# Scaling the probability rows of a hybrid attention layer on VectorE instead of GpSimd

### Which function is being tuned?

```python
def nsa_attention(q, kc, vc, ks, vs, kw, vw, gates, slopes, ...):
    ...
    p_cmp = jax.nn.softmax(jnp.where(c_valid, sc, NEG_INF), -1) * has_block
    o_cmp = jnp.einsum('bgrsc,bcgd->bsgrd', p_cmp.astype(v_cmp.dtype), v_cmp)
    ...
    o_slc = selected_attention(q, ks, vs, sel, slopes)
    o_win = banded_attention(q.reshape(B, S, G * R, dh), kw, vw, slopes, NSA_WINDOW)
    g = jax.nn.sigmoid(gates.astype(jnp.float32)).astype(q.dtype).reshape(B, S, G, R, 3)
    return g[..., 0:1] * o_cmp + g[..., 1:2] * o_slc + g[..., 2:3] * o_win

def hybrid_mixer(u, ...):
    ...
    o_a = nsa_attention(...)
    o_b = banded_attention(..., sinks)              # window of 128 keys, no branch gate
    y_a = o_a.reshape(B, S, NSA_Q) @ w_branch_a
    y_b = o_b.reshape(B, S, SWA_Q) @ w_branch_b
    merged = jax.nn.sigmoid(gate_a) * y_a + jax.nn.sigmoid(gate_b) * y_b
    return merged @ w_out
# around it: h = layer_norm(alpha*h + mixer); h = layer_norm(alpha*h + relu(h @ w_up)**2 @ w_down)
```

### What does the change do?

The instruction that multiplies a row by the reciprocal of its sum and by its gate is issued by VectorE, with the same operands. GpSimd's loop over the rows is gone. The scheduler takes `scale` as work of VectorE, ranked behind the reciprocal and ahead of the maxima, with new estimated durations, so the order on all engines is worked out anew.

```diff
-            "scale": [0.18 * len(u["row"]) + n / 1000 for (u, _), n in zip(PARTS, keys)],
+            "scale": [0.1 * len(u["row"]) + n / 1900 for (u, _), n in zip(PARTS, keys)],
...
-               "dve": ("out", "o_low", "gelu_cube", "gelu_end", "cmp_low", "kw_low", "low", "sums", "maxima", "ks_low",
-                       "split_low"), "pool": ("scale",)}
+               "dve": ("out", "o_low", "gelu_cube", "gelu_end", "cmp_low", "kw_low", "low", "sums", "scale", "maxima", "ks_low",
+                       "split_low")}
...
-        pool.wait_ge(gate_fixed, 1)
-        pool.wait_ge(gate_ready, 1)
-        def scale(u, r):
-            pool.wait_ge(scale_ready, u["part0"] + r + 1)
-            for i, (what, _, keys, at) in enumerate(u["row"]):
...
-                pool.tensor_scalar(row, row, row_s[:, c:c + 1],
-                                   1.0 if what == "swa" else gate[:, column:column + 1],
-                                   ALU.mult, ALU.mult).then_inc(probs_ready, 1)
-
-        for _, n in ORDER["pool"]:
-            scale(*PARTS[n])
...
+        def scale(u, r):
+            dve.wait_ge(gate_fixed, 1)
+            dve.wait_ge(scale_ready, u["part0"] + r + 1)
+            for i, (what, _, keys, at) in enumerate(u["row"]):
+                row = probs(u)[:, r, at:at + keys]
+                c = u["seg0"] + r * len(u["row"]) + i
+                column = BRANCHES * (R * u["g"] + r) + {"cmp": 0, "slc": 1, "win": 2, "swa": 0}[what]
+                dve.tensor_scalar(row, row, row_s[:, c:c + 1],
+                                  1.0 if what == "swa" else gate[:, column:column + 1],
+                                  ALU.mult, ALU.mult).then_inc(probs_ready, 1)
...
+            elif kind == "scale":
+                scale(*PARTS[n])
```

More of the change, by code:

```diff
@@ L665, in _ @@
                            fill=MASKED, base=0, channel_multiplier=-1).then_inc(t_win_ready, 1)
-        pool.wait_ge(gate_fixed, 1)
-        pool.wait_ge(gate_ready, 1)
-        def scale(u, r):
-            pool.wait_ge(scale_ready, u["part0"] + r + 1)
-            for i, (what, _, keys, at) in enumerate(u["row"]):
-                row = probs(u)[:, r, at:at + keys]
-                c = u["seg0"] + r * len(u["row"]) + i
-                column = BRANCHES * (R * u["g"] + r) + {"cmp": 0, "slc": 1, "win": 2, "swa": 0}[what]
-                pool.tensor_scalar(row, row, row_s[:, c:c + 1],
-                                   1.0 if what == "swa" else gate[:, column:column + 1],
-                                   ALU.mult, ALU.mult).then_inc(probs_ready, 1)
-        for _, n in ORDER["pool"]:
-            scale(*PARTS[n])
     @block.scalar
```

### Where does the old version spend its time?

How to read it: one execution, slowest core, us unless ns; L and a number is a source line. 1 busy time by engine, 2 the same in 40 slices (tenths; PEclk the granted TensorE clock), 3 DMA queues, 4 the chain that set the end, 5 groups by cost and what they waited for, 6 DMA issues and landing times.

```text
span 313.7 us, 4397 instructions; the slowest of 8 cores (312.0 to 313.7 us)
## 1 busy us (share of the span) xinstructions
PE 293.2 (93%) x1581; PEld 246.0 (78%) x1581; DVE 260.8 (83%) x380; ACT 223.0 (71%) x340; POOL 61.3 (20%) x63
## 2 busy tenths in 40 slices
PE   7899975999999999999999999987999999999991
PEld 3688844999998887788887786765788888888891
DVE  2478999477986979999997999998999889889486
ACT  3565992195777698989689995925969779779430
POOL 4003297017011410793353000000000000000000
PEclk9999999899999999999999999997999999999997
DMA  7999798022794068403038999999999999999001
GB/s 140 313 326 334 247 294 258 7 67 73 217 330 187 0 181 297 195 0 136 0 134 262 252 361 336 338 337 335 337 345 332 345 341 334 337 338 338 28 2 67
DMA packets 12134, 71.39 MB, mean 228 GB/s; under 512 B 1424, under 2 KB 1696, under 8 KB 4944
## 3 DMA queue, kind: packets, MB, share of 16 engines
q1 hardware_dynamic: 11808, 70.36, 67.8%
q0 software_dynamic: 304, 0.74, 1.0%
HBM read 70.57 MB, written 0.52 MB: 227 GB/s over the span
## 4 chain that ended last, share of the span: by engine, by line
PE 68%; DVE 21%; DMA 5%; issue 2%; ACT 2%; POOL 1%; SPq 0%; DVEq 0%
PE ps L1246 50%; DVE w_lo L941 12%; PE ps L1435 4%; PE ps L1287 4%; PE ps L1422 4%; PE ps L1407 4%; DMA w_raw<-w_q 3%; DMA x_raw<-x_t 2%; DVE pt_lo L1077 1%; PE ps L1616 1%; DVE k_slc L949 1%; DVE kcs L995 1%; DVE kcs L994 1%; ACT k_slc L706 1%; DVE stats L1174 1%
## 5 line engine op out<-in xcount | busy, mean ns | idle before, releaser
L941 DVE TENSOR_TENSOR w_lo<-w_raw,w_hi 128x1024 fp32r<-128x1024 f32 (+3 forms) x130 | 149.3, 1196 | 12.3 <-ACT w_hi L699 11.6
L699 ACT ACTIVATE w_hi<-w_raw 128x1024 fp32r<-128x1024 f32 (+3 forms) x130 | 120.9, 986 | 10.1 <-DMA w_raw<-w_q 3.0
L1246 PE MATMUL ps<-w_hi,turned_hi 128*128 128x512 f32 (+1 forms) x88 | 33.4, 394 | 2.7 <-DVE w_lo L941 2.5
L1246 PE MATMUL ps<-w_lo,turned_hi 128*128 128x512 f32 (+1 forms) x88 | 32.1, 380 | 0.0
L1246 PE MATMUL ps<-w_hi,turned_lo 128*128 128x512 f32 (+1 forms) x88 | 32.0, 378 | 0.0
L1077 DVE TENSOR_TENSOR pt_lo<-ps,pt_hi 128x512 fp32r<-128x512 f32 (+1 forms) x32 | 21.2, 684 | 3.6 <-ACT pt_hi L805 3.4
L1246 PEld LDWEIGHTS ps<-w_hi,turned_hi 128*128 128x128 f32 x88 | 16.6, 192 | 7.0 <-issue 3.0
L1246 PE MATMUL ps<-w_hi,u_hi 128*128 128x256 f32 (+1 forms) x96 | 21.7, 321 | 0.2 <-DVE u_lo L1215 0.2
L1246 PE MATMUL ps<-w_lo,u_hi 128*128 128x256 f32 (+1 forms) x96 | 21.5, 319 | 0.0
L1246 PE MATMUL ps<-w_hi,u_lo 128*128 128x256 f32 (+1 forms) x96 | 21.5, 318 | 0.0
L1246 PE MATMUL ps<-w_hi,xh 128*128 128x256 f32 (+3 forms) x56 | 19.1, 341 | 2.4 <-DVE w_lo L941 2.4
(11 more groups left out here) (200 smaller groups left out, 651.3 us busy)
## 6 DMA issues: line engine op xcount, KB each, us to landing
w_raw<-w_up SPq DMA_DIRECT2D x16, 1024.0 KB, 22.4
w_raw<-w_down SPq DMA_DIRECT2D x16, 1024.0 KB, 23.5
w_raw<-w_gate SPq DMA_DIRECT2D x8, 1024.0 KB, 7.3
w_raw<-w_q SPq DMA_DIRECT2D x4, 1024.0 KB, 8.4
w_raw<-w_cmp_w SPq DMA_DIRECT2D x4, 1024.0 KB, 6.4
w_raw<-w_branch SPq DMA_DIRECT2D x4, 1024.0 KB, 5.7
w_raw<-w_out SPq DMA_DIRECT2D x4, 1024.0 KB, 13.7
x_raw<-x_t SPq DMA_DIRECT2D x7, 512.0 KB, 12.2
```

The costliest lines, as they stand in the source:

```text
L699: act.activation(hi_of(n)[:, tiles], unit(w_raw, RAW_SLOT, n)[:, tiles], ACT.Copy).then_inc(w_hi_ready, 1)
L941: dve.tensor_tensor(lo_of(n)[:, tiles], unit(w_raw, RAW_SLOT, n)[:, tiles], hi_of(n)[:, tiles], ALU.subtract).then_inc(w_lo_ready, 1)
L1246: done = pe.matmul(to, stat, moving[columns], start=first and n == 0, stop=last and n == 2)
```

### How fast was the old version?

| | |
|---|---|
| time before, median of 3 runs | 317.73 us (316.69 to 327.22) |
| the profiled execution, its own time | 315.61 us |
| its span on the slowest core (all: 312.0 to 313.7) | 313.7 us |
| TensorE matmul busy | 293.2 us (93%) |
| VectorE busy | 260.8 us (83%) |
| ScalarE busy | 223.0 us (71%) |
| GpSimd busy | 61.3 us (20%) |
| chain that ended last | PE 68%, DVE 21%, DMA 5%, issue 2%, ACT 2%, POOL 1% |

### What did the forecast say?

TensorE and VectorE were taken as both full from 130 to 170 us; 8.3 us of added scaling against 3.7 us of room, less the 1.78 us GpSimd wait, gave about 3 us more: 320.7 us, between 316.3 and 325.3 us.

### What happened to the run time?

New time over old: 1.0798, so slower.

The changed kernel takes 341.3 us (median of 341.06 to 343.9) against 318.49 us for the kernel before (median of 316.69 to 327.22): 22.8 us more by the medians. Some executions run longer with the cores of one die at a lower clock (one in four of the kernel before, 327.22 us, which its median includes; one in four of the run with the late pieces alone, 350.26 us; three in four of the first experiment, 339.2 to 342.9 us), and the ratios leave them out. By that ratio the changed kernel takes 1.0798 times as long (95% interval 1.0761 to 1.0834), some 25 us more. The forecast was 320.7 us.

A forecast was written before the change was run, and what follows sets the result against it.

The forecast's parts named there:

- one named link: Load queue: branch weights load only after the last row maximum (7.8 us wait), which now queues behind scaling on VectorE.
- the long rows: Scaling on VectorE of eight rows of 1,024 at 0.67 us and eight of 640 + 64 at 0.49 + 0.21 us.
- earlier gaps: Before the 40 us stretch, where VectorE has room: about four long rows, 2.7 us, fall there, as do the 128-key rows.
- idle time of the stretch: From 130 to 170 us VectorE has about 3.7 us to spare, most after 160 us, against some 8.3 us added.
- a wait of 1.78 us for GpSimd: One GpSimd scaling step on the critical chain, ahead of the last block's turning; it shrinks because rows are scaled sooner.
- the way to a faster kernel: Scheduler moves weight splits into VectorE's earlier gaps, hiding the added work; quicker rows save the GpSimd wait: about 316 us.
- Loads carry the delay to the end: After attention: the delay of about 3 us should reach the kernel's end in full, through the loads of branch weights.
- TensorE had nothing to win from quicker rows: From 130 to 170 us TensorE is busy 39.5 of 40 us, so a shorter chain per row cannot bring much.
- the prediction's estimate: Straight line through VectorE's 208 ns for 64 elements and 428 ns for 512: about 0.67 us for 1,024.

The follow-up runs named there:

- the run with the late pieces alone: Kernel before with only pieces, branch products, weight splits, gate outputs and last attention output in the changed kernel's places: 344.27 us, 1.0849 times the kernel before.
- the first experiment: Changed kernel with every engine in the written order of the kernel before, each scaling right behind its reciprocal on VectorE: 331.3 us against 317.0 us.

### Why was the prediction wrong?

It forecast about 3 us more, and the change cost 23 us by the medians (25 us by the ratio). Two things were missed, and one named link was wrong.

**The main cause: the loads for the rest of the kernel start some 20 us later, and they have little slack.** The scheduler charges VectorE for the scaling and, with fewer gaps left for them, writes 16 of the 32 gate pieces (quarters of the products with the gate weights) and their weight splits behind attention. Weight buffers come free only as those pieces are done, so the queue waits up to 32.3 us on TensorE and the DMA engines stand nearly idle (share 0.09 from 125 to 180 us, where the kernel before has 0.44). Behind attention the DMA engines are at a share of 0.99 and 331 GB/s from 168 to 288 us in the kernel before, and 0.99 and 333 GB/s from 190 to 312 us in the changed one: the same stream, about 22 to 24 us later, and the span is 25.9 us longer. Three runs show it. With GpSimd scaling as before and the changed kernel's order alone, the kernel took 336.9 us against 317.0. With GpSimd scaling and nothing but the pieces, the splits and what hangs on them moved to their late places, it took 344.3 us. With the order of the kernel before on every computing engine and only the loads held back until attention ended, it took 333.2 us against 317.2. Where the changed kernel loaded the output weights first, the wait for them went away, the wait for the next weights took its place, and 341.3 us became only 339.2: it is the stream as a whole that is late. In all seven kernels that ran (before, changed and five variants) the end came 136 to 141 us after the moment when 38 MB were still to be loaded.

How the loss divides between the late loads and TensorE's own late work is not shown, since no run had the pieces late and the loads on time. From 180 us to the end TensorE was busy for 135.7 us in the changed kernel against 122.3 before, and idle for 23.9 us against 11.4. The late pieces are some 11 us of that work (an estimate: 16 pieces of 0.7 us, as one takes in the chain). The late loads alone, without this work, cost 16 us.

**The estimate of the scaling was near, the estimate of the room for it was not.** The prediction put the long rows at 11.0 us, and they took 13.6; it then let 2.7 us of that fall into earlier gaps and 3.7 us into idle time of the stretch, and took off a wait of 1.78 us for GpSimd, which left 3. With VectorE scaling and every engine in the order of the kernel before, the kernel took 331.3 us against 317.0: nothing was hidden. The idle time was real, but most of it lay behind the work that would have had to use it. In the kernel before, from the timeline (start, duration, engine, operation, idle before it):

```profile
165.56 0.17 DVE L1072 RECIPROCAL row_s<-row_l 128x2 f32<-128x2 f32 x1
...
168.90 1.29 DVE L1077 TENSOR_TENSOR pt_lo<-ps,pt_hi 128x512 fp32r<-128x512 f32 x2 [2.06 <-ACT pt_hi L805]
```

The last reciprocal is at 165.6 us, and the largest gap, 2.06 of the 3.7 us, ends at 168.9. From 130 to 160 us VectorE had about 1 us free in 30. So full, it passed on all that it was given: with the scaling on it, in the order of the kernel before, the last row maximum came at 176.4 us instead of 163.0, and attention ended 14.1 us later.

**The order was taken as fixed, or as a help.** The prediction mentioned the scheduler only as the way to a faster kernel, by moving splits into earlier gaps. It did the opposite. In the changed kernel this keeps attention short, which ends at 179.1 us against 180.3, so the 14 us that the scaling costs in the old order do not appear there; they are paid as late pieces and, through these, as late loads, and the bill is 23 to 25 us instead of 14. The two costs are no sum: the scaling alone costs 14 us and the new order alone 20 us. In the new order, the scaling on VectorE instead of GpSimd adds only 4 to 5 us (341.3 against 336.9), and attention ends 4.4 us later with it (179.1 against 174.7).

**Loads carry the delay to the end: right, but by another link.** The prediction had the last row maximum hold the branch weights. In the kernel before that is so for the last of their four loads alone, issued at 163.08 us, and for the residual rows behind it; the first goes out at 127.21 us. In the changed kernel that maximum comes 1.4 us later than before (164.4 against 163.0), while the first load of residual rows goes out 19.9 us later (183.3 against 163.5), held by the buffers of the late pieces.

**TensorE had nothing to win from quicker rows: right.** A row of 1,024 is scaled in 0.80 us instead of 1.20, and no run shows a gain. The Trainium skill, GPSIMD Engine Reference, section "Engine selection", gives elementwise work to VectorE and calls GpSimd's one-input operations roughly line-rate. Here GpSimd took one and a half times as long for a row of 1,024 and was still the better place, because it was free. The Trainium skill, Perfetto Trace Analysis, section "Optimizing Scalar/DVE Operations", says that work may be taken off a saturated VectorE, but that giving it to GpSimd might not help, as the two share a read port. The trace bears this out on one side only. VectorE was not slowed: its weight split of 1,024 elements took 1,212 ns in the stretch with GpSimd's scaling and 1,217 ns in the changed kernel. GpSimd was: it scaled 640 elements in 0.88 us, but in 1.77 us where that met one weight split of VectorE and in 2.85 us where it met two. From the kernel before, two rows of 640 + 64 without a weight split, then one row beside a split:

```profile
159.15 2.70 POOL L676 TENSOR_SCALAR p_wc<-p_wc,row_s,gate 128x640 f32<-128x640 f32 x4 [4.69 <-DVE row_s L1072]
...
163.05 1.20 DVE L941 TENSOR_TENSOR w_lo<-w_raw,w_hi 128x1024 fp32r<-128x1024 f32 x1
163.23 2.15 POOL L676 TENSOR_SCALAR p_wc<-p_wc,row_s,gate 128x640 f32<-128x640 f32 x2 [1.39 <-DVE row_s L1072]
```

This also explains the GpSimd step of 1.78 us on the critical chain, which the prediction took off as a wait that a faster row would shorten: half of it comes of meeting the split.

### What carries over to other kernels?

Before work is moved onto an engine that is nearly full in a stage (here VectorE, with 1 us free in 30), look where its idle time sits: a gap behind the last instruction that could use it is no room, and without room the full duration can be the price. Where a host program orders the instructions by estimated costs, a changed entry is a changed order on every engine, so write out both orders and compare which work crosses the end of the stage. Then ask what that work releases: here the last stage loads at a DMA share of 0.99, its end followed the loads at 136 to 141 us in seven kernels, and putting one load ahead of another only moved the wait.

### What did the runs show of the hardware?

The granted clock of TensorE followed its idle time. In the run with the loads held back TensorE was busy for 4.69 us of 190 to 200 us and for 0.08 us of the next 10; the granted clock went from 0.94 to 0.50, that is the lower level of 1.2 GHz, and was still at a mean of 0.71 in the 10 us after, when TensorE was full. So part of this stall is paid twice, once as idle time and once at the lower clock.

VectorE's multiplication by two columns of scalars took 309 ns for 64 elements and 802 ns for 1,024. Its operations with constants had taken 208 ns for 64 elements and suggested about 670 ns for 1,024 (the prediction's estimate): roughly 0.1 us less for each instruction.

A scaling on GpSimd took longer while VectorE ran a weight split, and the split did not: in the kernel before, all three scalings of 640 elements that took longer than 0.89 us overlapped such a split (1.77, 1.77 and 2.85 us). In the run with the new order and GpSimd scaling none of the eight met one, and they took 0.87 to 0.89 us.
